# Reordered mixers A and B beside mixer R, probabilities of B scaled on GpSimd, last update in halves

### Which function is being tuned?

```python
x = x + 0.5 * swiglu(rmsnorm(x, ffn1_norm[l]), ffn1_w_gu[l], ffn1_w_down[l])      # F stages
...
# layer 0, mixer A: gated delta rule, 8 heads of 128, chunks of 64
qkv = silu(causal_depthwise_conv(qkv, w_conv)); q = l2norm(q) * DK ** -0.5; k = l2norm(k)
L = where(strict, einsum("bhnid,bhnjd->bhnij", kb, k) * decay, 0.0)
sol = triangular_solve(L, rhs, lower=True, unit_diagonal=True)
a_qk = einsum("bhnid,bhnjd->bhnij", q, k) * decay
o = rmsnorm(o, out_norm) * silu(zf)
y = o @ w_out
...
# layer 1, mixer B: sliding window attention with sinks, 16 heads of 64, 4 key heads
s = where(valid, einsum("bnqhgd,bnkhd->bnhgqk", q, kk) * (B_HD ** -0.5), -inf)
p = softmax(concatenate([s, sink], axis=-1), axis=-1)[..., :-1]
o = einsum("bnhgqk,bnkhd->bnqhgd", p, vv)
y = o @ w_out + b_out
...
# second block, 16 meta tokens before the 256: mixer R
y = mixture of bidirectional retention (8 heads) and latent attention (8 heads), each gated, @ w_o
h = h + swiglu(rmsnorm(h, norm_ffn_w), ...)      # F4
return rmsnorm(h, norm_final_w)[:, N_META:]      # "end"
```

### What was edited?

In mixer B GpSimd multiplies all probabilities by the reciprocal sums, where VectorE did the part of the second block; the exponentials of the sinks are one instruction for a pair, with their argument formed on VectorE; the transposed probabilities are copied in two halves, by ScalarE ahead of the exponentials and by VectorE. One piece of the output product moves from behind the pipeline into it. In mixer A the masks are added right behind the evictions, the second decay product comes behind the first step of the inverse, the outputs of the first half of the heads are finished before the second half, and slots are split at other places. Mixer R has a few calls in other places. At the start the second weight slot lands in two halves, and the constants are loaded after x has landed. At the end x is multiplied by the norm's weight ahead of the root, the last chunk is updated by blocks, and GpSimd makes the last chunk of y. Several semaphores are merged.

```diff
+            if g == 1 and not per:
+                sp.dma_start(dst[:, 0:nk // 2], src[:, 0:nk // 2]).then_inc(l_half, 16)
+                src, dst = src[:, nk // 2:nk], dst[:, nk // 2:nk]
...
+            if st == "F4" and c == 3:
+                n = (2 * UNITS + 4) * ffn_no[st] + 2 * UNITS + c
+                for b in range(2):
+                    xb = x[:, 2 * c + b, tok]
+                    if b == 0:
+                        dve.wait_ge(s_first, 4)
+                    else:
+                        dve.wait_ge(w_used, g + n_pair)
+                    nc.vector.scalar_tensor_tensor(xb, ps[:, b0 + b, SEQ:], scale, xb, ALU.mult, ALU.add).then_inc(s_add, 1)
+                    dve.wait_ge(s_add, n + b + 1)
+                    nc.vector.scalar_tensor_tensor(xb, ps[:, b0 + b, 0:SEQ], scale, xb, ALU.mult, ALU.add).then_inc((s_xh, s_x)[b], 1)
+                return
...
+        def end_squares(act, c):
+
+            w0 = VEC_ROWS[NORM_OF["end"]]
+            if c == 3:
+                act.wait_ge(s_xh, 1)
+                nc.scalar.activation(sq[:, 6, QT], x[:, 6, QT], ACT.Square)
+                act.wait_ge(s_x, 4 * norm_no["end"] + 4)
+                nc.scalar.activation(sq[:, 7, QT], x[:, 7, QT], ACT.Square).then_inc(s_sq, 1)
+                return
+            squares(act, "end", c)
+            for k in (2 * c, 2 * c + 1):
+                ins = nc.scalar.activation(y[:, k, QT], x[:, k, QT], ACT.Copy, scale=vec[:, w0 + k:w0 + k + 1])
+            ins.then_inc(s_yw, 1)
...
         def other_loads(pool):
+            for c in range(4):
+                pool.wait_ge(l_x[c], 16)
+                nc.gpsimd.memset(eps_t[:, 4 + c:5 + c], 0.0).then_inc(s_x, 1)
             for name in KEPT:
                 pool.dma_start(kept[name][:, :], dram[name]).then_inc(l_ones, 16)
             pool.dma_start(conv[:, :], dram["vectors"][:, VEC_N:]).then_inc(la_tab, 16)
-            for c in range(4):
-                pool.wait_ge(l_x[c], 16)
-                nc.gpsimd.memset(eps_t[:, 4 + c:5 + c], 0.0).then_inc(s_x, 1)
 
         def first_pe(pe):
...
             reciprocal_root(dve, "end")
             dve.wait_ge(s_rstd, norm_no["end"] + 1)
-            for c in range(4):
-                scaled_x(dve, "end", y, c).then_inc(s_y, 1)
+            for c in range(3):
+                dve.wait_ge(s_yw, c + 1)
+                yc = y[:, 2 * c:2 * c + 2, QT]
+                nc.vector.tensor_tensor(yc, yc, over_pair(rstd[:, QT], [P, 2, SEQ]), ALU.mult).then_inc(s_y, 1)
+
+        def last_pool(pool):
+            w0, yc = VEC_ROWS[NORM_OF["end"]], y[:, 6:8, QT]
+            w = vec[:, w0 + 6:w0 + 8].unsqueeze(2).broadcast_to([P, 2, SEQ])
+            pool.wait_ge(s_xh, 1)
+            pool.wait_ge(s_x, 4 * norm_no["end"] + 4)
+            nc.gpsimd.tensor_tensor(yc, x[:, 6:8, QT], w, ALU.mult).then_inc(s_yp, 1)
+            pool.wait_ge(s_yp, 1)
+            pool.wait_ge(s_rstd, norm_no["end"] + 1)
+            nc.gpsimd.tensor_tensor(yc, yc, over_pair(rstd[:, QT], [P, 2, SEQ]), ALU.mult).then_inc(s_yp, 1)
...
-            out_part(0, [0], range(0, half))
+            out_part(0, [0, 1], range(0, half))
             out_turn(0, 1)
-            out_part(0, [1], range(0, half))
             out_turn(1, 1)
...
             def masked_rows(g):
                 dve.wait_ge(sa["gr"], g + 1)
+                if g >= 2:
+                    dve.wait_ge(sa["kqu"], 2 * g - 2)
                 nc.vector.tensor_tensor(a_dec[:, g % 2], four(5), bc4(a_tab["a_mask"][:, :]), ALU.add).then_inc(sa["dm"], 1)
 
-            def decayed(g):
+            def decayed(g, w):
                 dve.wait_ge(sa["dec"], g + 1)
-                if g == 0:
+                if g == 0 and w == 0:
                     dve.wait_ge(sa["tt"], 9)
-                for w, dst in enumerate((a_LT, a_AT)):
-                    if w == 0:
-                        dve.wait_ge(sa["tt"], 9 + g)
-                    dve.wait_ge(sa["kq"], 2 * g + w + 1)
-                    nc.vector.tensor_tensor(dst[:, 4 * g:4 * g + 4], four(6 + w), a_dec[:, g % 2], ALU.mult).then_inc(sa["kqu"], 1)
+                if w == 0:
+                    dve.wait_ge(sa["tt"], 9 + g)
+                dve.wait_ge(sa["kq"], 2 * g + w + 1)
+                dst = (a_LT, a_AT)[w]
+                nc.vector.tensor_tensor(dst[:, 4 * g:4 * g + 4], four(6 + w), a_dec[:, g % 2], ALU.mult).then_inc(sa["kqu"], 1)
 
             def first_inverse(g):
...
+                if 12 <= m <= 15:
+                    masked_rows(m - 12)
                 if 2 <= m <= 13:
                     conv_of(m - 1)
...
                 if m >= 13:
-                    decayed(m - 13)
+                    decayed(m - 13, 0)
                     first_inverse(m - 13)
+                    if m < 16:
+                        decayed(m - 13, 1)
...
+                if q == 1:
+                    decayed(3, 1)
...
             out_gated(0, 0)
+            out_gated(1, 0)
+            low_out(0, 0)
+            low_out(1, 0)
             out_factor(0, 1)
-            low_out(0, 0)
-            out_gated(1, 0)
+            out_factor(1, 1)
             out_scaled(0, 1)
-            low_out(1, 0)
-            out_factor(1, 1)
+            out_scaled(1, 1)
             out_gated(0, 1)
-            out_scaled(1, 1)
             out_gated(1, 1)
             low_out(0, 1)
...
             for j in range(PAIRS):
                 pool.wait_ge(sbn["r"], 2 * j + 2)
-                part = b_p[:, j % 3, :, Q_PARTS[0]]
-                nc.gpsimd.tensor_tensor(part, part, b_r[:, 2 * j:2 * j + 2, 0].unsqueeze(2).broadcast_to([P, 2, P]),
-                                        ALU.mult).then_inc(sbn["pp"], 1)
+                for t in range(2):
+                    part = b_p[:, j % 3, :, Q_PARTS[t]]
+                    ins = nc.gpsimd.tensor_tensor(part, part, b_r[:, 2 * j:2 * j + 2, t].unsqueeze(2).broadcast_to(list(part.shape)),
+                                                  ALU.mult)
+                ins.then_inc(sbn["pp"], 1)
...
+                elif i == 9:
+                    out_part(0, [0, 1], range(4, 6))
                 elif i == 10:
-                    out_part(0, [0, 1], range(4, 6))
+                    out_part(0, [0, 1], range(6, 7))
...
+                if i < PAIRS:
+                    ahead.to(g0 + min(6 + i // 2, 9))
+                if LAG <= i < PAIRS + LAG:
+                    j = i - LAG
+                    act.wait_ge(sbn["pt"], j + 1)
+                    if j >= 2:
+                        act.wait_ge(sbn["o"], j - 1)
+                    nc.scalar.activation(b_pt[:, j % 2, 0], ps[:, 2, 0:BS], ACT.Copy).then_inc(sbn["ptc"], 1)
+                ahead.to(g0 + min(6 + i // 2, 9))
                 if i < PAIRS:
                     pair = slice(2 * i, 2 * i + 2)
-                    act.wait_ge(sbn["nm"], i + 1)
+                    act.wait_ge(sbn["nm"], 2 * i + 2)
                     if i >= 3:
                         act.wait_ge(sbn["pt"], i - 2)
                     for e in range(2):
@@ -1756,24 +1828,19 @@
                         for t in range(2):
                             nc.scalar.activation(b_p[:, i % 3, e, Q_PARTS[t]], b_s[:, i % 2, e, Q_PARTS[t]], ACT.Exp,
                                                  bias=b_nm[:, h, t:t + 1], accum_out=b_sum[:, h, t:t + 1])
-                        ins = nc.scalar.activation(b_es[:, h], b_nm[:, h], ACT.Exp, bias=b_sink[:, h:h + 1])
-                    ins.then_inc(sbn["ex"], 1)
-                if LAG <= i < PAIRS + LAG:
-                    j = i - LAG
-                    act.wait_ge(sbn["pt"], j + 1)
-                    if j >= 2:
-                        act.wait_ge(sbn["o"], j - 1)
-                    nc.scalar.activation(b_pt[:, j % 2], ps[:, 2:4, 0:BS], ACT.Copy).then_inc(sbn["ptc"], 1)
+                    act.wait_ge(sbn["se"], i + 1)
+                    nc.scalar.activation(b_es[:, pair], b_es[:, pair], ACT.Exp).then_inc(sbn["ex"], 1)
             out_act(act, "B", next_of("B"), 1, ahead)
 
         def b_dve(dve, ahead):
...
                     nc.vector.tensor_reduce(b_mx[:, pair, 0], b_s[:, i % 2, :, 0:P], AX.X, ALU.max)
-                    nc.vector.tensor_reduce(b_mx[:, pair, 1], b_s[:, i % 2, :, P:BS], AX.X, ALU.max).then_inc(sbn["mx"], 1)
-                    dve.wait_ge(sbn["mx"], i + 1)
+                    nc.vector.tensor_reduce(b_mx[:, pair, 1], b_s[:, i % 2, :, P:BS], AX.X, ALU.max).then_inc(sbn["nm"], 1)
+                    dve.wait_ge(sbn["nm"], 2 * i + 1)
                     nc.vector.scalar_tensor_tensor(b_nm[:, pair], b_mx[:, pair], -1.0, b_ns[:, pair].unsqueeze(2).broadcast_to([P, 2, 2]),
                                                    ALU.mult, ALU.min).then_inc(sbn["nm"], 1)
+                    dve.wait_ge(sbn["nm"], 2 * i + 2)
+                    nc.vector.tensor_tensor(b_es[:, pair], b_nm[:, pair], b_sink[:, pair].unsqueeze(2).broadcast_to([P, 2, 2]),
```

(64 more changed lines are left out.)

85 lines of the change are left out of this document (49 added, 36 removed), and 8 rows, old and new, of tables (sa, sr).

### Where does the old version spend its time?

How to read it: one execution, slowest core, us unless ns; L and a number is a source line. 1 busy time by engine, 2 the same in 40 slices (tenths; PEclk the granted TensorE clock), 3 DMA queues, 4 the chain that set the end, 5 groups by cost and what they waited for, 6 DMA issues and landing times.

```text
span 1532.9 us, 26031 instructions
## 1 busy us (share of the span) xinstructions
PE 1487.5 (97%) x10398; PEld 1336.2 (87%) x10398; DVE 1096.9 (72%) x1312; ACT 770.4 (50%) x998; POOL 108.6 (7%) x99
## 2 busy tenths in 40 slices
PE   8999999988999999999998999999999999999997
PEld 6888899888988888888886888889998988988886
DVE  6887678865687857887569588766756786787854
ACT  6544459733545435544447555454345453555432
POOL 2000200110000000000101100003012010300000
PEclk9999999999999999999999999999999999999999
DMA  8664576320456466654563265448453242656451
GB/s 282 194 205 151 170 214 186 125 75 2 138 189 194 131 217 195 198 179 160 181 198 111 87 208 173 158 164 265 139 175 107 90 152 85 204 178 205 132 191 62
DMA packets 243965, 247.84 MB, mean 162 GB/s; under 512 B 4992, under 2 KB 241552, under 8 KB 243888
## 3 DMA queue, kind: packets, MB, share of 16 engines
q1 hardware_dynamic: 242112, 243.29, 49.6%
q0 software_dynamic: 1056, 2.30, 0.5%
q10 hardware_dynamic: 720, 1.17, 0.2%
HBM read 245.70 MB, written 1.05 MB: 161 GB/s over the span
## 4 chain that ended last, share of the span: by engine, by line
PE 85%; DVE 6%; ACT 5%; issue 2%; DMA 1%; POOL 1%; ACTq 0%; DVEq 0%; SPq 0%; POOLq 0%
PE ps L338 37%; PE ps L339 19%; PE ps L1981 2%; ACT whi L302 2%; DVE wlo L308 2%; PE ps L1982 2%; PE ps L1983 2%; PE ps L478 2%; PE ps L342 1%; PE ps L343 1%; PE ps L344 1%; PE ps L479 1%; PE ps L1195 1%; PE ps L1993 1%; DMA raw<-in_ffn_w_gu 1%
## 5 line engine op out<-in xcount | busy, mean ns | idle before, releaser
L308 DVE TENSOR_TENSOR wlo<-raw,whi 128x2048 fp32r<-128x2048 f32 (+3 forms) x259 | 533.7, 2092 | 88.7 <-ACT whi L302 88.5
L338 PE MATMUL ps<-u,whi 128*128 128x512 f32 x1600 | 560.4, 395 | 0.0
L302 ACT ACTIVATE whi<-raw 128x2048 fp32r<-128x2048 f32 (+3 forms) x259 | 436.5, 1724 | 54.2 <-PE ps L339 44.7
L339 PE MATMUL ps<-u,wlo 128*128 128x256 f32 x1600 | 450.8, 282 | 0.0
L338 PEld LDWEIGHTS ps<-u,whi 128*128 128x128 f32 x1600 | 300.6, 188 | 68.3
L338 PE MATMUL ps<-h,whi 128*128 128x512 f32 x880 | 308.1, 394 | 0.0
L339 PEld LDWEIGHTS ps<-u,wlo 128*128 128x128 f32 x1600 | 302.4, 189 | 0.0
L339 PE MATMUL ps<-h,wlo 128*128 128x256 f32 x880 | 247.5, 281 | 0.0
L338 PEld LDWEIGHTS ps<-h,whi 128*128 128x128 f32 x880 | 165.4, 188 | 38.0
L339 PEld LDWEIGHTS ps<-h,wlo 128*128 128x128 f32 x880 | 166.1, 189 | 0.0
L562 ACT ACTIVATE gate_a<-gate_s 128x512 f32<-128x512 f32 x55 | 34.8, 632 | 207.1 <-DVE gate_s L575 207.1
(11 more groups left out here) (392 smaller groups left out, 2374.8 us busy)
## 6 DMA issues: line engine op xcount, KB each, us to landing
raw<-in_ffn_w_gu SPq DMA_DIRECT2D x87, 1024.0 KB, 5.8
raw<-in_ffn_w_down SPq DMA_DIRECT2D x32, 768.0 KB, 5.7
raw<-in_w_in SPq DMA_DIRECT2D x22, 1024.0 KB, 5.3
raw<-in_ffn_w_down SPq DMA_DIRECT2D x32, 640.0 KB, 4.6
raw<-in_a_w_in SPq DMA_DIRECT2D x16, 1024.0 KB, 5.8
raw<-in_w_ffn_gate SPq DMA_DIRECT2D x11, 1024.0 KB, 5.4
raw<-in_w_ffn_up SPq DMA_DIRECT2D x11, 1024.0 KB, 6.8
raw<-in_b_w_in SPq DMA_DIRECT2D x6, 1024.0 KB, 7.5
```

The costliest lines, as they stand in the source:

```text
L302: nc.scalar.activation(whi[:, s, 0:n], raw[:, s, 0:n], ACT.Copy).then_inc(w_hi, 1)
L308: nc.vector.tensor_tensor(wlo[:, s, 0:n], raw[:, s, 0:n], whi[:, s, 0:n].bitcast(F32), ALU.subtract).then_inc(w_lo, 1)
L338: nc.tensor.matmul(o, whi[:, s, w], both, start=(first and k == 0), stop=False)
L339: ins = nc.tensor.matmul(o[:, 0], wlo[:, s, w], both[:, 0], start=False, stop=(last and k == nk - 1))
```

### How fast was the old version?

| what | before |
|---|---|
| median of 3 runs | 1534.09 us (1533.38 to 1534.21) |
| the profiled execution, its own time | 1534.65 us |
| its span in the trace | 1532.9 us |
| TensorE matmul busy | 1487.5 us (97%) |
| VectorE busy | 1096.9 us (72%) |
| ScalarE busy | 770.4 us (50%) |
| GpSimd busy | 108.6 us (7%) |
| mean granted TensorE clock | 0.991 |

### What was expected?

The prediction took TensorE's 45.4 us of waits as the most that can be won; 4 (B) + 2.5 (A) + 0.5 (R) + 2 (end) + 0.5 (start) = 9.5 us, taken as 8.5, gave 1525.6 us, range 1518.5 to 1533.

### What happened to the run time?

Run time went down by 1.2%.

| what | before | after |
|---|---|---|
| median | 1533.74 us (1529.93 to 1534.21, 4 runs) | 1515.38 us (1514.24 to 1515.61, 4 runs) |
| ratio, 95% interval | | 0.9884 [0.9867, 0.9901] |
| span of the profiled execution | 1532.9 us | 1513.8 us |
| TensorE matmul busy | 1487.5 us | 1480.3 us |
| the rest of the span (TensorE waits) | 45.4 us | 33.5 us |

The account below looks back on a forecast made before the run.

Parts of the forecast that it names:

- waits as the ceiling, matmuls as a constant: Whole kernel: TensorE busy 1487.5 of 1532.9 us, matmuls stay the same, so at most 45.4 us of waits can be won.
- the wait for h to halve and little else: Mixer A: finishing q = 0 first returns about half of the 3.0 us wait, the rest a little; 2.5 us.
- a leaner loop over the eight pairs of heads: Mixer B: VectorE loses about 1.07 us, gains 0.15 + 0.4, net 0.5 us a pair; 4 of 8.9 us won.
- GpSimd's 768 elements: Mixer B: GpSimd does all scaling, some 1.9 us, with most of an iteration of five to six us for it.
- The end: Behind mixer R: last update per block, narrower square and shorter scaling of y; 2 us in the sum.
- The narrower update and square: End: updates of 2 x 0.4 instead of 2 x 0.69 us behind the last matmul, square half as wide; together 0.9 us.
- The scaling of y: End, behind the root: three wide products on VectorE beside one on GpSimd need about 2.1 instead of 3.26 us; 1.1 less.
- The small terms: Start: earlier halves of the second weight slot and x ahead of the constants, 0.5 us, a guess; mixer R: 0.5 us.

### Why the forecast direction was right and the size wrong

**The main cause is mixer A.** With the change of A alone the kernel took 1521.9 instead of 1533 us, 11.5 of the 18 us (interval 9.0 to 14.1; 11.0 between the medians); the forecast had given A 2.5 us. With the change of B alone it took 1527.6 us, 6.0 us less (3.8 to 8.1; 5.4 between the medians). Together these are 17.5 us, or 16.4 between the medians, so start, mixer R and end leave little.

**The step that failed: waits as the ceiling, matmuls as a constant.** The forecast took TensorE's 1487.5 busy us as fixed because the matmuls stay the same, and counted only waits, 9.5 us of them. Waits fell by 11.9 us (45.4 to 33.5). But busy time fell as well, by 7.2 us with the same 10,398 matmuls, since a busy us is worth half where the granted clock is 0.50. While TensorE had work, the trace before shows six such stretches (in A from about 322, 356 and 377 us, in B from 796, 834 and 848 us), and the trace after one; in mixer A alone busy time went from 224.6 to 219.5 us, which is 1.7 us for each of the three stretches lost. The page hid it: its clock row shows 9 in each of 40 slices, and a mean of 0.991 looks harmless. In windows of 5 us the same trace shows 0.66 (321 to 326, 356 to 361, 376 to 381 and 796 to 801 us). The Trainium skill, "TensorE: Matmul & The Clock Gate", section "What's actually happening", says that "the default state is throttled, and activity releases the throttle". The traces agree behind the last matmul, where the granted clock is 0.50 to the end (from 1527 us before, from 1508 us after), and differ at the start, where it reads 1.00 from the first us, before the first matmul at 1.6 us.

**How much of A is clock.** Three traces with A's code unchanged (the kernel before, the one with all of B's change, the one with the new splits at B's entry) have 223.1 to 226.2 us busy in A and 12.9 to 13.2 us of waits. Three with A's change (the kernel after, A's change alone, and the kernel after with half of the scaling back on VectorE) have 219.3 to 220.9 us busy and 5.8 to 6.4 us of waits. The two groups don't overlap: A's change gave some 7 us of waits and some 5 us of busy time (2 to 7, by which traces are compared).

**Mixer A, waits: mis-sized too.** The forecast expected the wait for h to halve and little else, 2.5 us; it gave no price to the new places of the weight splits. The waits in A fell from 13.2 to 6.4 us. Two parts of the change did most of it. Moving the places of the weight splits alone gave 5.7 us (interval 3.5 to 7.8; 5.4 between the medians): VectorE no longer spends 2.27 us on a weight slot of the output product, which begins 60 us later, while TensorE waits for the decay products of the last group. That wait fell from 3.5 to 1.4 us, all waits of A by 4.2 us, and in its trace all three stretches at half clock went. Finishing the first half of the heads ahead of the second alone gave 3.5 us (2.0 to 5.1): the wait of 3.0 us ahead of the output product went whole, and not by half. The rest of A's change (masks, decays and decay products in new order, other banks of PSUM, where TensorE's results land, for the turns and steps of the inverse) was not run alone; what is left for it and for the interplay is 11.5 - 5.7 - 3.5 = 2.3 us, less than the intervals can hold apart.

**What decides the clock stays open.** In the traces looked at, each stretch at half clock began in or shortly behind a wait, but the wait alone does not decide it. Near 356 us the kernel before and the kernel with only the splits at B's entry moved run the same code of A, and TensorE stands for 0.7 us in both; the one trace then has just over 3 us at half clock, the other none. The wait of 3.0 us for h was followed by just over 3 us at half clock in the kernel before, by almost 7 us with B's change alone, though A's code is the same, and by none with A's weight splits moved. No kernel was traced twice, so whether that last difference comes from the moved splits or from one execution differing from the next is not shown; nor is which wait bought which us of clock. The runs vary in the same way: 26 of the kernel before went from 1529.9 us at a mean clock of 0.995 to 1536.5 us at 0.989. The four of the kernel after had 0.996 to 0.997.

**Mixer B: the sum near by luck, the places wrong.** The forecast put 4 us on a leaner loop over the eight pairs of heads. B's change alone gave 6.0 us, and 6.4 us lie between the traces, but not in the loop: from first to last score it took 37.3 us before, 38.6 us in four other traces with B's loop unchanged, and 37.3 and 38.1 us with B's change. TensorE's waits inside it were 5.7 to 5.8 us unchanged and 5.1 to 5.5 us with the change, so that step is 0.2 to 0.7 us of waits and not 4. The 4.6 us in the loop that TensorE had stood for ScalarE's copy went, but the waiting came back elsewhere: 2.5 us for GpSimd's scaling, whose first turn took 3.56 instead of 1.61 us beside a weight split of VectorE, 1.5 us in front of the output product with no releaser shown, and 1.0 us for VectorE's masked scores. The gain lies ahead of the first scores (3.9 us against the trace before, 3.1 us against three others; with the weight splits there moved alone the kernel was 3.1 us faster by the ratio and 1.9 between the medians), which the forecast had not priced, and behind the last (20.9 to 21.2 us became 17.7 and 18.4). GpSimd's scaling of the second block is not worthless: with it put back on VectorE the kernel after took 1519.7 instead of 1515.4 us and B's stretch 467.9 instead of 463.7, of which 1.1 us are waits and 3.1 are busy time, the clock again. The intervals of the two times overlap, so the size is not settled. GpSimd's 768 elements took 1.61 us where 1.9 was forecast, when no weight split stood beside them.

**The end: mis-sized.** Forecast 2.0 us, measured between the traces 0.5 us for everything behind mixer R. The narrower update and square gave 0.7 us (3.4 to 2.65 us from the last update to the start of the root, 0.9 forecast). The scaling of y was to shrink from 3.26 to 2.1 us and took 2.96, since VectorE's second product stood for 1.67 us, beginning while GpSimd's product of 1.70 us ran; from the root to the end the kernel after is 0.6 us slower (9.06 against 8.48 us). That GpSimd's product is what VectorE stood for was not tried by a run without it. The Trainium skill, "SBUF — State Buffer", section "Who interferes with whom", says that a VectorE instruction with two inputs in SBUF contends with a GpSimd instruction that reads SBUF, and that issue order decides who is held up. In mixer B this case agrees: a weight split of 2.28 us took 3.15 us behind a GpSimd product, and GpSimd's 1.61 us became 3.56 us behind a weight split.

**The small terms.** The start gave 1.4 instead of 0.5 us, and mixer R, forecast 0.5 us faster, came out 1.1 us slower between the traces; neither was run alone.

### What carries over to other kernels?

Before taking matmul time as a floor, read the granted clock in slices of a few us: a stretch at half clock is busy time that better packing may give back, so count beside a wait the half clock that may follow it. One trace gives only one draw of these stretches; compare stages over every trace in which their code is the same. In a kernel that prepares weights ahead on engines which also feed the matmuls, look at each long preparation that stands in front of a short operation for which TensorE waits, and move it to where its engine idles; here that was the largest single part that was run alone. Work moved to GpSimd beside VectorE shortened mixer B here, but in the tail, where both started on the same signal, the products won 0.3 us of the 1.1 expected and the end came 0.6 us later.

### What was not expected of the hardware?

The same code of mixer A, with the same 0.7 us of waiting near 356 us, ran at half clock for just over 3 us in one trace and at full clock in another. The same wait of 3.0 us was followed by half clock of just over 3 us, of almost 7 us, or of none. VectorE's 128x512 product of two operands took 0.69 us at first and the next stood 1.67 us more beside a GpSimd product of 1.70 us, so two engines sharing the four chunks needed 2.96 us where VectorE alone, with eight narrower operations, had needed 3.26 us.
